# Three sums of squares over head columns, from VectorE reductions to GpSimd halving additions

**Trace summary.** The page is one execution under the profiler, slowest core; times in us unless marked ns, Lnnn a source line. Parts: engine busy times, 40 slices in busy tenths (PEclk is TensorE's granted clock), DMA queues, the critical chain, the costliest instruction groups (busy, mean ns, idle before and its releaser), DMA issues.

```text
span 1518.6 us, 19777 instructions
## 1 busy us (share of the span) xinstructions
PE 1169.7 (77%) x8185; PEld 692.2 (46%) x8185; DVE 524.7 (35%) x941; ACT 372.8 (25%) x616; POOL 25.5 (2%) x50
## 2 busy tenths in 40 slices
PE   8998989976556566666666666665656999999998
PEld 8776778532112112122122122121221778999887
DVE  6998976411011011010010110110110578665546
ACT  5646544301001000000000000100100364465434
POOL 1000111000000000000000000000000000000000
PEclk9999989987788878688787787788876999999999
DMA  8553525899999999999999999999999763555551
GB/s 287 190 201 121 184 78 204 347 427 426 425 429 426 428 428 427 428 427 428 428 427 427 428 428 426 429 428 427 428 428 428 261 206 114 182 176 195 182 180 54
DMA packets 58615, 493.30 MB, mean 325 GB/s; under 512 B 6666, under 2 KB 8260, under 8 KB 33988
## 3 DMA queue, kind: packets, MB, share of 16 engines
q1 hardware_dynamic: 57620, 491.54, 79.4%
q10 hardware_dynamic: 944, 1.05, 0.2%
HBM read 491.52 MB, written 1.05 MB: 324 GB/s over the span
## 4 chain that ended last, share of the span: by engine, by line
DMA 53%; PE 30%; DVE 3%; issue 1%; ACT 0%; SPq 0%; DVEq 0%; ACTq 0%
DMA arena<-in_expert_w_down 18%; DMA arena<-in_expert_w_up 18%; DMA arena<-in_expert_w_gate 17%; PE ps L1900 7%; PE ps L1809 7%; PE ps L2229 4%; PE ps L1814 4%; PE ps L2247 1%; PE ps L1879 1%; PE ps L2053 1%; PE ps L2078 1%; DVE w_split L1090 1%; PE ps L2306 1%; PE ps L1883 0%; PE ps L1783 0%
## 5 line engine op out<-in xcount | busy, mean ns | idle before, releaser
L1090 DVE TENSOR_TENSOR w_split<-ring,w_split 128x1024 fp32r<-128x1024 f32 (+3 forms) x178 | 200.8, 1135 | 104.0 <-ACT w_split L668 102.7
L2229 PE MATMUL ps<-ring,arena 128*32 128x512 f32 x1024 | 164.7, 783 | 92.4 <-DMA ring<-in_expert_w_up 64.5
L2229 PE MATMUL ps<-arena 128*32 128x512 f32 x1024 | 170.6, 812 | 83.3 <-DMA arena<-in_expert_w_up 57.3
L668 ACT ACTIVATE w_split<-ring 128x1024 fp32r<-128x1024 f32 (+3 forms) x178 | 175.4, 990 | 200.5 <-PE ps L1814 143.1
L1545 DVE TENSOR_TENSOR arena<-arena,ps 128x512 f32<-128x512 f32 x16 | 11.0, 687 | 504.2 <-PE ps L2229 504.2
L1552 DVE TENSOR_TENSOR xs<-ps,xs 128x512 f32<-128x512 f32 x64 | 39.7, 683 | 289.4 <-PE ps L2255 289.4
L2229 PEld LDWEIGHTS ps<-arena 128*32 128x32 f32 x1024 | 34.5, 135 | 212.2 <-DMA arena<-in_expert_w_up 96.3
L2229 PEld LDWEIGHTS ps<-ring,arena 128*32 128x32 f32 x1024 | 33.3, 129 | 214.6 <-DMA ring<-in_expert_w_up 104.2
L1900 PE MATMUL ps<-hT_hi,w_split 128*128 128x256 f32 x608 | 111.4, 284 | 0.2 <-DVE arena L1716 0.2
L2247 PE MATMUL ps<-arena 128*32 128x256 f32 x1056 | 80.2, 455 | 32.3 <-DMA arena<-in_expert_w_down 27.8
L2247 PE MATMUL ps<-ring,arena 128*32 128x256 f32 x928 | 71.7, 461 | 43.1 <-DMA ring<-in_expert_w_down 40.1
(11 more groups left out here) (350 smaller groups left out, 1364.5 us busy)
## 6 DMA issues: line engine op xcount, KB each, us to landing
arena<-in_expert_w_gate SPq DMA_DIRECT2D x35, 2048.0 KB, 35.6
ring<-in_expert_w_up SPq DMA_DIRECT2D x35, 2048.0 KB, 36.3
ring<-in_expert_w_gate SPq DMA_DIRECT2D x29, 2048.0 KB, 36.1
arena<-in_expert_w_up SPq DMA_DIRECT2D x29, 2048.0 KB, 37.2
arena<-in_expert_w_down SPq DMA_DIRECT2D x25, 2048.0 KB, 33.6
ring<-in_expert_w_down SPq DMA_DIRECT2D x21, 2048.0 KB, 34.4
ring<-in_w_ff SPq DMA_DIRECT2D x32, 1024.0 KB, 5.0
ring<-in_w_in SPq DMA_DIRECT2D x24, 1024.0 KB, 5.0
```

The costliest lines, as they stand in the source:

```text
L668: act.activation(w_split[:, n % WBUFS, 0, 0:cols], slot_view(slot, cols)[:, n % 2, :], ACT.Copy).then_inc(split_hi, 1)
L1090: dve.tensor_tensor(buf[:, 1, :], w, buf[:, 0, :].bitcast(F32), ALU.subtract).then_inc(split_lo, 1)
L2229: m = pe.matmul(ps[j * CAP:(j + 1) * CAP, bank, :], xe[:, kt, :], w[:, r, j * FCOL:(j + 1) * FCOL], start=kt == 0, stop=kt == KT - 1, skip ...
```

**Starting point.**

- time, median of 3 runs: 1518.27 us (1515.26 to 1518.33)
- time of the profiled execution: 1520.72 us
- its span: 1518.6 us
- PE (TensorE) busy: 1169.7 us, 77%
- DVE (VectorE) busy: 524.7 us, 35%
- ACT (ScalarE) busy: 372.8 us, 25%
- POOL (GpSimd) busy: 25.5 us, 2%, 50 instructions

**Reference program.**

```python
def _rms_norm(x, w):
    xf = x.astype(jnp.float32)
    y = xf * lax.rsqrt(jnp.mean(xf * xf, axis=-1, keepdims=True) + EPS)
    return (y * w.astype(jnp.float32)).astype(x.dtype)
...
    k_r = jnp.broadcast_to(k_rope[:, :, None, :], (b, t, MLA_HEADS, MLA_ROPE_DIM))
    k = jnp.concatenate([k_nope, k_r], axis=-1)
    q = _rms_norm(q, mla_q_hnorm_w)
    k = _rms_norm(k, mla_k_hnorm_w)
...
    o_mla = _mla_attention(...)
    o_diff = _diff_attention(...)
    merged = gate_a * o_mla + gate_b * o_diff
    x = x + jnp.einsum('btc,cd->btd', merged, w_out)
    h2 = _rms_norm(x, ffn_norm_w)
    return x + _expert_choice_moe(h2, router_w, expert_w_gate, expert_w_up, expert_w_down)
```

**Change tried.** VectorE no longer reduces the three buffers of squares of the MLA heads. GpSimd adds the upper half of each head's columns to the lower half, in place, until one column (or three, then added one by one) is left; the last addition writes the sum where the reduction wrote it, and raises `sq_read`. VectorE makes four low parts in a row, waits for the third set of sums, and goes on with the addition of the shared columns and the roots as before.

```diff
--- before.py
+++ after.py
@@ -617,6 +617,26 @@
                                     channel_multiplier=-1))
             pool.tensor_scalar(upto, upto_f, 1.0, None, ALU.mult).then_inc(count_ready, 1)
             pool.tensor_scalar(ones_r, ones[:, :], 1.0, None, ALU.mult).then_inc(count_ready, 1)
+
+            def halved_sums(n, squares, out):
+
+                pool.wait_ge(sq_ready, n + 1)
+                width = squares.shape[2]
+                while width % 2 == 0:
+                    width //= 2
+                    ins = pool.tensor_tensor(squares[:, :, 0:width] if width > 1 else out, squares[:, :, 0:width],
+                                             squares[:, :, width:2 * width], ALU.add)
+                    if width > 1:
+                        step(ins)
+                if width == 3:
+                    step(pool.tensor_tensor(squares[:, :, 0:1], squares[:, :, 0:1], squares[:, :, 1:2], ALU.add))
+                    ins = pool.tensor_tensor(out, squares[:, :, 0:1], squares[:, :, 2:3], ALU.add)
+                ins.then_inc(sq_read, 1)
+
+            for g in range(GROUPS):
+                halved_sums(1 + g, sq[:, 0:HEADS * QK].rearrange("p (n d) -> p n d", d=QK),
+                            ss_h[:, g * HEADS:(g + 1) * HEADS].unsqueeze(2))
+            halved_sums(3, sq.rearrange("p (n d) -> p n d", d=NOPE), ss_h[:, HALVES * HEADS:].unsqueeze(2))
             pool.wait_ge(hO_evac, DHEADS)
             pool.wait_ge(sq_read, 5)
             for h in range(HALVES):
@@ -1303,15 +1323,8 @@
 
             n_heads = HALVES * HEADS
             ss_q, ss_k, rstd_q, rstd_k = ss_h[:, 0:n_heads], ss_h[:, n_heads:], rstd_h[:, 0:n_heads], rstd_h[:, n_heads:]
-            def query_sums(g):
-                head_sums(1 + g, sq[:, 0:HEADS * QK].rearrange("p (n d) -> p n d", d=QK), ss_q[:, g * HEADS:(g + 1) * HEADS])
-
-            query_sums(0)
-            low_parts("dk", 3, 4)
-            query_sums(1)
-            low_parts("dk", 4, 6)
-            head_sums(3, sq.rearrange("p (n d) -> p n d", d=NOPE), ss_k)
-            low_parts("dk", 6, 7)
+            low_parts("dk", 3, 7)
+            dve.wait_ge(sq_read, 4)
             ss_k4 = ss_k.rearrange("p (g h n) -> p g h n", g=GROUPS, h=HALVES)
             step(dve.tensor_tensor(ss_k4, ss_k4, ss_kr.unsqueeze(1).unsqueeze(3).to_broadcast([P, GROUPS, HALVES, IN_GROUP]), ALU.add))
             roots(ss_h, rstd_h, 2 * n_heads, QK)
```

**Outcome.** The kernel now needs 0.74% more time.

The changed kernel takes 1529.97 us (median of 6 runs, 1526.75 to 1533.27) against 1518.73 us for the kernel before (6 runs, 1515.26 to 1521.84): ratio 1.0074, 95% interval 1.0058 to 1.009. It is slower by 11.2 us by the medians, about twice the loss forecast. The profiled executions have spans of 1528.8 and 1518.6 us, 10.2 us apart.

The account below looks back on a forecast made before the run. It took TensorE to be held at the last key tile by a serial chain of ScalarE squares, GpSimd sums, then VectorE's roots and low part; 1518.3 plus 5.2 us of delay gave 1523.5 us, range 1519.5 to 1528.

Parts of the forecast that it names:

- The chain: Key projection: three sums share one buffer of squares, so ScalarE and GpSimd alternate; sums of the keys done at 92.1 us.
- VectorE's relief: Key projection: taking three reductions, 5.8 us, off VectorE gives back at most TensorE's 0.75 us wait before the last tile.
- The price of the sums: GpSimd: 0.19 us plus 2.17 ns an element; 4.8 us per query group with waits, 5.7 us for the keys.
- The last low part: VectorE makes the last key tile's low part after sums and roots, ending at 96.8 us against 91.4.
- That the delay reaches the end: Next stage and expert weights' stream follow the last key tile, so the delay carries through: 1518.3 + 5.2 = 1523.5 us.
- The strongest case against: GpSimd takes about half its rows' price, sums ready by 86.7 us, the 0.75 us wait goes too: 1517.6 us.
- The slow side case: GpSimd's additions take 2.7 ns an element instead of 2.17, giving about 1526 us.

**Why the prediction was wrong: right chain, collisions with VectorE and a clock left out.**

The main cause of the 11.2 us is that TensorE stands still 7.54 us (0.75 before), and 1.98 us for ScalarE just ahead of that, at the last tile of the dk projection (the differential keys). TensorE needs the low part of this tile's weights there, what rounding left out of their high part. VectorE makes it, and in its program it stands behind the wait for the three sets of sums and behind the chain of small operations that makes the inverse roots; and the sums were ready at 96.15 us instead of 85.5. With the sums left on GpSimd and only that wait moved behind the next tiles' work, the kernel took 1523.33 us, ratio 1.003 (1.0014 to 1.0047) instead of 1.0074 (1.0058 to 1.009). In its trace dk was evacuated 3.35 us late instead of 10.35, but the squares of dk then waited for the longer third set, and the next sums were 6.5 us late; so about 3.8 of the 7.2 us between the two profiled spans are shown as the work of the moved wait. The rest, 1.85 us before the first set and 1.8 us between the second attention and the experts, came in stretches that the edit doesn't touch and in which TensorE's clock was higher.

- **The chain: right.** The forecast said that the squares share one buffer, so that the sums become a serial chain through ScalarE and GpSimd, and that VectorE's relief is worth 0.75 us at most. The timeline shows the turns, with GpSimd waiting 1.60 and 2.02 us for ScalarE's squares, and VectorE idle for 9.72 us at the end of the chain. With only the keys' sums on GpSimd the chain is shorter, its last low part 3.5 us late, and the kernel took 1522.45 us against 1519.45 for the kernel before. What VectorE's relief is worth by itself was not measured.
- **The price of the sums: the term that was mis-sized, and the step that failed.** The forecast gave GpSimd 4.8 us for each set of queries and 5.7 for the keys, worked out from one long and one short operation, and nothing for what VectorE does at the same time. Measured were 6.47, 6.80 and 5.77 us. With one more wait that keeps VectorE quiet during the second set, that set took 5.04 us (one execution). Its seven additions lasted 4.56 us together, as forecast (4.6); the waits between them were 0.48 us and not 0.2. Collisions with VectorE are the rest, 1.43 and 1.76 us, together 3.2 us. In the third set VectorE had nothing to do, and there the price was right. That the two engines exclude each other is what "SBUF — State Buffer" of the Trainium skill says (section "Who interferes with whom"): a VectorE instruction with two SBUF inputs contends with a GpSimd instruction that reads SBUF, and the one that comes second blocks until the first is over. The trace agrees: a VectorE subtraction of 1.2 us took 2.04 us, and a 384 addition of 1.01 us took 1.89, each ending about one own length after the other's end. I had not asked which VectorE instructions would run beside the sums. The trace of the kernel before had a sign of it, in two GpSimd products of one shape in the second attention, of which the first started at 225.31 us, beside a low part that ran from 224.96 to 226.31:

```profile
225.31 3.21 POOL L629 TENSOR_TENSOR arena<-arena,row 128x1024 f32<-128x1024 f32 x1
...
230.58 2.36 POOL L629 TENSOR_TENSOR arena<-arena,row 128x1024 f32<-128x1024 f32 x1
```

- **The last low part: forecast at 96.8 us, came at 100.9.** The delay forecast was 5.4 us by its own times (the text wrote 5.3, and the sum added 5.2); it was 9.5. The 4.1 us more are 3.2 of collisions, 0.5 of the waits between the additions of the two query sets, and some 0.4 of handovers and rounding.
- **TensorE's clock: left out.** The idle engine's clock fell from 1.00 to 0.50 (1.2 GHz), and the four matmuls at that tile took 2.07 us instead of 1.20, 0.87 us more. With the wait moved, the clock stayed at 1.00 up to 104 us and they took 1.20. So dk was evacuated 9.5 + 0.87 us late, 10.35 by the timeline. The next eight matmuls also ran slowly, 1.91 instead of 1.07 us for each four, but that cost nothing: the kernel before waits 0.48 and 1.02 us for VectorE soon behind, and the changed one doesn't.
- **That the delay reaches the end: right.** 10.35 us at the evacuation of dk, 10.31 at the first expert's matmuls, 10.2 in the span.
- **The strongest case against, GpSimd at half its price and 1517.6 us: did not come.** The slow side case in the forecast, 2.7 ns an element and about 1526 us, was the nearer one, but for another reason: the additions were not slow, they were blocked.

What stays open: where the last 1 us between the profiled spans' 10.2 and the medians' 11.2 comes from; it lies within the spread of either kernel's runs.

**To carry to other kernels.**

Before work goes to a second engine, follow who waits for its last result, and what else stands behind that wait in the waiting engine's program; here moving one wait took the loss from 11.2 to 3.9 us by the medians, and the trace shows 3.8 us of that as its own work. Price GpSimd beside VectorE, not alone: list the VectorE instructions with two SBUF inputs that will run in the same microseconds, and add up to the length of each to GpSimd's chain (here two low parts of 1.2 us cost it 1.76 us). Where several results share one buffer, the slower reader's time is paid once for every turn of the buffer.

**What the runs showed of the hardware that I had not expected.**

Small VectorE operations suffer most from a collision, in proportion to their length. Timelines of VectorE and GpSimd in the changed kernel:

```profile
74.26 1.63 DVE L1319 TENSOR_TENSOR arena<-arena,row 128x64 f32<-128x64 f32 x1
...
73.49 2.32 POOL L627 TENSOR_TENSOR xn<-xn 128x768 f32<-128x768 f32 x1 [39.90 <-ACT xn L722]
```

A 64-element product that took 0.23 us before took 1.63 us, and ended at 75.89, just behind the addition that ended at 75.81. A 16-element addition on GpSimd took 1.07 us instead of 0.22, beside a low part that ended at 79.88.

TensorE's granted clock also differed at places of the program that no edit touched, which bears on how far single spans can be compared. The 10 us window behind about 200 us of the work, at the same place of the program, each starting with the same VectorE operation of the second attention, in the kernel before, in the changed one, and in the one with the wait moved:

```profile
200.30:210.30 10.00, 8.75 (x43) 7.85 (x44) 4.60 (x11) 5.40 (x15) 0.00 (x0) 0.66 0.01 2
```

```profile
210.60:220.60 10.00, 8.76 (x43) 7.86 (x44) 4.52 (x10) 5.30 (x14) 0.00 (x0) 0.66 0.01 2
```

```profile
205.01:215.01 10.00, 8.75 (x67) 8.24 (x68) 7.57 (x18) 7.85 (x21) 0.00 (x0) 1.00 0.01 2
```

The granted clock is 0.66, 0.66 and 1.00, and the execution at 1.00 gets 67 matmuls done where the others get 43 and 43. From the start of such a window to the first expert matmuls the work is the same in all five kernels, and its time follows the clock. Where the mean clock of the ten windows from there on was 0.949, in the kernel before and in the changed one, it took 91.4 us. At 0.966 it took 89.55 us (the wait moved) and 89.8 (only the keys' sums on GpSimd), and at 0.983 it took 88.5 (VectorE kept quiet during the second set). The start of the program differs as well, here in the kernel before and in the one with the wait moved:

```profile
9.00:15.00 6.00, 4.48 (x23) 4.51 (x24) 4.90 (x10) 4.23 (x10) 0.00 (x0) 0.72 0.84 313
...
9.00:15.00 6.00, 4.87 (x39) 4.90 (x39) 5.02 (x11) 5.32 (x13) 0.00 (x0) 1.00 0.85 314
```

The changed kernel's clock is 0.72 there too, and the execution at 1.00 was 1.85 us ahead of it when GpSimd's first set began. These traces are of different kernels, one execution each; but the mean clock of 16 executions of the kernel before also ran from 0.866 to 0.878. Two such stretches give some 3.7 us between executions, which goes some way to a spread of 6.6 us between runs of one kernel (1515.26 to 1521.84); that this is its cause was not tested.
